# Modulation and key contraction in quarters, and outside products placed behind the next key products, in a two-mixer diffusion block

## The chip, the cores and the metric

The kernel runs on all 8 cores of one Trainium2 chip. Each core computes 32 of the 256 output tokens, reads its own stream of weights from HBM, and talks to no other core. The metric is the device time of the slowest core in microseconds (us).

## The reference

One layer with batch 1, 256 latent tokens, 256 context tokens and width 2048:

```
shift, scale, gate = split(silu(c) @ w_ada + b_ada)          # for x; the same with c_ctx for the context
h   = rms_norm(x) * (1 + scale) + shift                      # 512 tokens with the context
a_q, a_i, a_ff, a_fb, a_g, b_q, b_k, b_v, b_rf, b_rb, b_g, m_a, m_b = split(h @ w_in)
o_a = two-way gated linear recurrence (16 heads, 128 x 128), gates from a_ff, a_fb
o_b = two-way gated linear attention (4 heads, 256 x 512), column-major order,
      decay = log_sigmoid(rank-16 product + bias) / 16, keys b_k, queries b_q
y   = sigmoid(m_a) * (norm(o_a) * silu(a_g)) @ w_pa + sigmoid(m_b) * (norm(o_b) * silu(b_g)) @ w_pb
out = rms_norm(x + gate * (y @ w_out))
```

Every scan of the latent tokens starts from the final state of the context scan. All arithmetic is float32. The large key products are split: a weight tile and the hidden state are each written as a high and a low part, and three products of parts (high-high, high-low, low-high) are summed.

## The kernel before

**The stream.** All weights come as 256 tiles of 1 MB in one fixed order, `STREAM`, issued by SyncE on one queue into ring buffers (`RING` = 5 until late in the kernel). A tile is issued when the buffer that `PLACES` gives it has been released: a unit (`M`) when TensorE has used it, a key tile (`K`) when VectorE has written the low part of its second half (`lo_done`). SyncE waits for the releases in order.

**Units.** `GROUPS` names the contractions over the 32 own tokens. A unit is one tile of such a group (`group_unit`, L680 and L665): eight or sixteen matmul records into one of two PSUM banks. `mod0` and `mod1` are the halves of the modulation (shift and scale), 16 units each; then 8 units `bq`, 16 `aq`, and so on.

**The head.** Units 0 to 39. At unit 8 the tokens, normalised, are transposed into `xT` (L890), two feature tiles per unit. When a half of the modulation is complete, ScalarE copies it, TensorE turns it (`modT`, L690), VectorE adds the biases, and for each of the half's 8 feature tiles VectorE and ScalarE apply the modulation (L1303, L1016), ScalarE writes the high part `h_hi` (L1020) and VectorE the low part `h_lo` (L1279). ScalarE splits key tiles into `w_hi` (`split_hi`, L986), VectorE into `w_lo` (`split_lo`, L1247), in two buffers each.

**Keys of the second mixer.** There are `B_TILES` = 8 key tiles. `key_half` (L852 to L855) contracts half of the 16 feature tiles for one of them: 24 matmuls over 512 tokens. The first halves run in the head among units 20 to 35 and are kept in `k_part`; the second halves run in steps 0 to 7. `rank_half` (L866) makes the low-rank products in the same two halves. After the second of them GpSimd clears and fetches the decay weights, ScalarE copies and VectorE splits them (L1330).

**Steps.** 40 steps follow: 0 to 7 for the second mixer's keys, 8 to 39 for the gate keys of the first mixer (two `key_half` each). A step has 3 units (4 in six steps that come later) and its `side_steps`. For key tile i of the second mixer: `tp` (turn, L756) at step i+1; `pm` (column order, L762) and `z` (decay products, L772) at step i+2; `out` (products of the own queries with all outside keys, L781) at step i+`OUT_STEP` = i+3; `outT` turns each pair of them. Between `z` and `out` lies a chain: ScalarE makes absolute value, Relu, Exp and Ln (`decays`, L1107 to L1118), GpSimd adds (L604), ScalarE takes exponentials (L1124 to L1126), and VectorE scans twice (`outside_b`, L1368 to L1396). ScalarE's Relu into buffer d waits until VectorE has released it (`f_used`). From step 11 the levels of the second mixer follow (`lev`), later the sums `g`.

In a step TensorE issues its key products, the units with `z` ahead of the last one, and then all other side steps. VectorE and ScalarE handle step k-1's results in their iteration k, `split_hi` and `split_lo` first.

**The tail.** After step 39 come the remaining 50 units (`ai`, `pa`, `out` and two more) with the first mixer's last levels and weighted sums.

Of the kernel before, what the change touches and what calls it, by code (L numbers as in the profile page):

```python
# [7 lines left out]
F32 = mybir.dt.float32  # L8
# [10 lines left out]
P = 128  # L19
# [49 lines left out]
GROUPS = (("mod0", 16), ("mod1", 16), ("bq", 8), ("aq", 16), ("bg", 16), ("gate", 16), ("mb", 16), ("ag", 16),  # L69
          ("ma", 16), ("bv", 16), ("pb", 16), ("ai", 16), ("pa", 16), ("out", 16))  # L70

M_BANK = dict(zip([name for name, _ in GROUPS], (0, 1, 0, 1, 0, 1, 0, 1, 0, 1, 1, 0, 1, 0)))
# [7 lines left out]
M_HEAD = FIRST_UNIT["aq"]  # L80
K_STEPS = B_TILES + 2 * A_HEADS
OUT_STEP = 3
LEV_STEP = OUT_STEP + B_TILES
# [6 lines left out]
def units_in(k):  # L90

    return 4 if G_STEP <= k < G_STEP + G_STEPS else 3
# [10 lines left out]
KEY_HALVES = B_TILES // 2  # L103

HALVES_AT = [KT + i for i in (4, 7, 10, 12, 14, 16, 18, 19)]
KEYS_COME = [KT + i for i in (1, 7, 11, 16)]
# [7 lines left out]
STREAM.append(("K", KEY_HALVES))  # L114
for _k in range(K_STEPS):

    if _k < B_TILES and _k % 2:
        STREAM.append(("K", KEY_HALVES + (_k + 1) // 2))
    elif _k > B_TILES:
        STREAM.append(("K", _k))  # L120
    if _k < B_TILES and _k % 2 == 0:
        USED_UP.append((None, ("K", KEY_HALVES + _k // 2)))
    elif _k >= B_TILES:
        USED_UP.append((None, ("K", _k)))
# [13 lines left out]
PARTS_EARLY = sum(u < 2 * KT for u in HALVES_AT)  # L138
# [40 lines left out]
def splits(k):  # L179

    if k <= B_TILES:
        return [B_TILES + 1 + k] if k else []
    return [2 * k, 2 * k + 1] if k < K_STEPS else []
# [8 lines left out]
def side_steps(k):  # L192

    todo = []
    if k == 0:
        todo += [("bqT",), ("rankT",)]
# [6 lines left out]
    if OUT_STEP + 2 <= k <= LEV_STEP and (k - OUT_STEP) % 2 == 0:  # L203
        todo.append(("outT", (k - OUT_STEP) // 2 - 1))
    if OUT_STEP <= k < LEV_STEP:
        todo.append(("out", k - OUT_STEP))
# [23 lines left out]
ALL_STEPS = [[("modT", 0), ("modT", 1)]] + [side_steps(k) for k in range(K_STEPS)] + [LAST_STEPS]  # L230
# [63 lines left out]
def build_program():  # L294
# [27 lines left out]
    with ExitStack() as stack:  # L322
# [75 lines left out]
        first = ExitStack()  # L398
        xT = sb("xT", [P, KT, SLOTS], F32, first)
# [75 lines left out]
        gain_used, bgk_neg_done = sem("gain_used"), sem("bgk_neg_done")  # L475
        part_done, bk_read, rank_read = sem("part_done"), sem("bk_read"), sem("rank_read")
# [47 lines left out]

        def low_of(eng, t):

            return eng.tensor_tensor(sc_lo[:, t, :], sc_a[:, t, :], sc_hi[t].bitcast(F32), ALU.subtract)
# [14 lines left out]
        def _(sp):  # L542
            for n, (slot, _, content) in enumerate(PLACES):
# [27 lines left out]
        def _(pool):  # L571
# [4 lines left out]
            def own_hidden(part):  # L576

                at = slice(part * KT // 2, (part + 1) * KT // 2)
                pool.wait_ge(h32_done, (part + 1) * KT // 2)
# [4 lines left out]
            pool.wait_ge(m_used, 2 * KT - RING)  # L584
# [5 lines left out]
            own_hidden(1)  # L590

            pool.wait_ge(h_done, KT)
            pool.wait_ge(rank_done, 2)
# [16 lines left out]
            for n, (what, dst) in enumerate(((B_GAIN, row_b), (A_GAIN, row_a), (X_OWN, x_own),  # L610
# [5 lines left out]
                if what == FINAL:  # L616

                    pool.wait_ge(half_used, 2 * K_STEPS - 1)
# [11 lines left out]
        def _(pe):  # L630
            def group_unit(u):
# [3 lines left out]
                if kt == 0:  # L635
                    if M_BEFORE[name]:
                        pe.wait_ge(m_read[M_BANK[name]], M_BEFORE[name])
                    if name in ("mod0", "mod1", "gate"):
# [8 lines left out]
                    elif name != "ai":  # L647
                        pe.wait_ge(own_done, 2)
                elif name == "bq" and kt == KT // 4:
                    pe.wait_ge(own_done, 2)  # L650
# [9 lines left out]
                elif name == "bq":  # L660
                    for part in range(2):
                        k = 2 * kt + part
                        at = part * (UNIT // 2)
                        for j in range(4):
                            mm = pe.matmul(bank[j * OWN:(j + 1) * OWN, 0:B_DK], h_own[:, k, :],  # L665
                                           w[:, at + j * B_DK:at + (j + 1) * B_DK], start=k == 0, stop=k == KT - 1)
                else:
                    for j in range(4):
                        if name in ("mod0", "mod1"):
                            lhs = c32[:, kt, :]  # L670
                        elif name == "gate":
# [56 lines left out]
            def side(step):  # L728
                kind, i = step[0], (step[1] if len(step) > 1 else None)
                if kind in ("bqT", "aqT", "obT", "oaT", "yT"):  # L730
                    turn_quarters(step, {"bqT": 3, "aqT": 4, "obT": 5, "oaT": 6, "yT": 7}[kind], 2 if kind == "bqT" else 4)
# [112 lines left out]
            def key_half(n, dst, half, first_slot=0):  # L844

                pe.wait_ge(lo_done, n + 1)
                for i in range(KT // 2):
                    kt = half * (KT // 2) + i
                    if n == 0:
                        pe.wait_ge(h_done, kt + 1)  # L850
                    hi, lo = w_hi[n % 2][:, i * P:(i + 1) * P], w_lo[n % 2][:, i * P:(i + 1) * P]
                    pe.matmul(dst, hi, h_hi[:, kt, first_slot:SLOTS], start=n < 2 * B_TILES and i == 0 or kt == 0,  # L852
                              stop=False)
                    pe.matmul(dst, hi, h_lo[:, kt, first_slot:SLOTS], start=False, stop=False)  # L854
                    mm = pe.matmul(dst, lo, h_hi[:, kt, first_slot:SLOTS], start=False,  # L855
                                   stop=n < 2 * B_TILES and i == KT // 2 - 1 or kt == KT - 1)
                mm.then_inc(half_used, 1)

            def rank_half(part):  # L860

                pe.wait_ge(wr_here, 16)
                pe.wait_ge(h_hi_done, (part + 1) * KT // 2)
                for kt in range(part * KT // 2, (part + 1) * KT // 2):
                    j = kt % 4
                    mm = pe.matmul(ps["a"][j * 2 * RANK:(j + 1) * 2 * RANK, :], wr_raw[:, kt * 2 * RANK:(kt + 1) * 2 * RANK],  # L866
                                   xT[:, kt, :], start=kt < 4, stop=kt >= KT - 4)
                mm.then_inc(rank_done, 1)

            XT_AT = 8  # L870
            for u in range(HALVES_AT[-1] + 1):
                if u in HALVES_AT:
                    n = HALVES_AT.index(u)
                    if n >= 2:
                        pe.wait_ge(part_done, n - 1)
                    else:
                        pe.wait_ge(xT_read, KT)
                    key_half(n, ps_k[n % 2][:, :], 0)
                    if n == 0:
                        rank_half(0)  # L880
                group_unit(u)
                for kt in range(2 * (u - XT_AT), 2 * (u - XT_AT) + 2):
# [997 lines left out]
```

## Time and profile before

| | |
|---|---|
| median of 3 runs | 905.62 us (901.7 to 918.51) |
| profiled execution | 902.79 us; span 900.8 us on its slowest core (887.2 to 900.8) |
| TensorE matmul busy | 782.6 us, 87% |
| VectorE, ScalarE, GpSimd busy | 409.6, 255.7, 57.6 us |
| granted TensorE clock, mean of the slowest core | 0.956 |
| moved by DMA | 277.41 MB, mean 308 GB/s |

Busy times are shares of the whole span; the stages have different limits, so they are read stage by stage. The clock is given as a share of the full 2.4 GHz. PE is TensorE, DVE VectorE, ACT ScalarE, POOL GpSimd, SP SyncE. L12 is line 12 of the kernel. In a timeline row the bracket gives the idle time just before the instruction and what ended it.

### The profile page before, as it was taken

Reading aid. Unit: us, or ns where it says so; the run is one execution under the profiler, and the core shown is the slowest. Engines: PE = TensorE matmul, PEld = TensorE weight load, DVE = VectorE, ACT = ScalarE, POOL = GpSimd, SP = SyncE. Lnnn points to the kernel's source line nnn. Section 1 sums busy time; section 2 is a strip of 40 time slices with the busy share of each in tenths; the row PEclk is TensorE's granted clock in tenths of the full one; section 3 lists DMA queues with packets and bytes.
Section 4 is the critical chain, followed back from the end, with each engine's and each line's share of the span. In section 5 each row is a group of like instructions: output and inputs, shape, how many; then the busy total and the mean of one; then the engine's idle time right before and its main releaser. Section 6 shows DMA issues by size and latency. Waiting matters only on the chain.

```text
span 900.8 us, 15155 instructions; the slowest of 8 cores (887.2 to 900.8 us)
## 1 busy us (share of the span) xinstructions
PE 782.6 (87%) x5453; PEld 528.8 (59%) x5453; DVE 409.6 (45%) x944; ACT 255.7 (28%) x416; POOL 57.6 (6%) x64
## 2 busy tenths in 40 slices
PE   1475899787989999999988999999999996999764
PEld 0032466454648667777766777677777783677210
DVE  1205115134766768888534344345456557332001
ACT  2226115226766621221213222212322211111100
POOL 1000010202111200000000000000000012400000
PEclk9997999999999989999999999999999997999886
DMA  9999999999797879989997797999999998999995
GB/s 271 338 335 339 314 322 333 280 333 329 245 320 224 267 269 338 288 300 317 306 314 252 271 323 269 308 337 326 325 334 342 311 360 282 336 343 341 316 342 217
DMA packets 39208, 277.41 MB, mean 308 GB/s; under 512 B 4752, under 2 KB 5088, under 8 KB 5856
## 3 DMA queue, kind: packets, MB, share of 16 engines
q1 hardware_dynamic: 37152, 268.71, 88.6%
q10 hardware_dynamic: 720, 4.21, 1.6%
q0 software_dynamic: 1264, 3.53, 1.3%
q8 instruction: 45, 0.74, 0.3%
q14 instruction: 27, 0.22, 0.1%
HBM read 276.17 MB, written 0.26 MB: 307 GB/s over the span
## 4 chain that ended last, share of the span: by engine, by line
PE 54%; DMA 33%; DVE 3%; ACT 3%; issue 2%; ACTq 1%; DVEq 1%; SPq 1%; POOL 0%; POOLq 0%
DMA raw<-weights 29%; PE bank L680 11%; PE bank L852 11%; PE bank L854 10%; PE bank L855 10%; DMA raw_late<-weights 4%; PE bank L657 2%; PE bank L705 2%; PE bank L700 2%; PE bank L701 1%; PE bank L715 1%; ACT w_hi L986 1%; DVE w_lo L1247 1%; PE bank L724 1%; SPq L561 1%
## 5 line engine op out<-in xcount | busy, mean ns | idle before, releaser
L852 PE MATMUL bank<-h_hi,w_hi 128*128 128x512 f32 (+1 forms) x640 | 244.2, 382 | 12.3 <-DVE w_lo L1247 12.3
L854 PE MATMUL bank<-h_lo,w_hi 128*128 128x512 f32 (+1 forms) x640 | 239.2, 374 | 0.0
L855 PE MATMUL bank<-h_hi,w_lo 128*128 128x512 f32 (+1 forms) x640 | 238.7, 373 | 0.0
L1247 DVE TENSOR_TENSOR w_lo<-raw,w_hi 128x1024 fp32r<-128x1024 f32 x76 | 91.3, 1223 | 184.6 <-ACT w_hi L986 184.4
L986 ACT ACTIVATE w_hi<-raw 128x1024 fp32r<-128x1024 f32 x76 | 78.7, 1055 | 291.4 <-DMA raw<-weights 262.2
L852 PEld LDWEIGHTS bank<-h_hi,w_hi 128*128 128x128 f32 x640 | 123.2, 192 | 39.1 <-issue 24.3
L855 PEld LDWEIGHTS bank<-h_hi,w_lo 128*128 128x128 f32 x640 | 122.6, 192 | 16.3
L854 PEld LDWEIGHTS bank<-h_lo,w_hi 128*128 128x128 f32 x640 | 122.8, 192 | 14.8
L680 PE MATMUL bank<-raw,small 128*32 128x512 f32 x256 | 44.2, 786 | 49.3 <-DMA raw<-weights 39.4
L680 PE MATMUL bank<-raw,h_own 128*32 128x512 f32 x616 | 73.3, 597 | 6.8 <-DMA raw<-weights 6.8
L680 PEld LDWEIGHTS bank<-raw,small 128*32 128x32 f32 x256 | 6.8, 121 | 74.9 <-issue 74.9
L680 PEld LDWEIGHTS bank<-raw,h_own 128*32 128x32 f32 x616 | 16.7, 109 | 45.4 <-issue 45.3
L680 PE MATMUL bank<-raw,e_state 128*32 128x512 f32 x168 | 26.2, 727 | 3.8 <-DMA raw<-weights 1.9
L604 POOL TENSOR_TENSOR a_state<-a_state,b_state 128x512 f32<-128x512 f32 x16 | 20.5, 1303 | 120.8 <-ACT b_state L1118 120.8
L623 POOL TENSOR_TENSOR h_sum_a<-h_hi,h_lo 128x512 f32<-128x512 f32 x16 | 20.4, 1309 | 98.2 <-PE bank L855 80.9
L1215 ACT ACTIVATE w_hi<-bank 128x512 fp32r<-128x512 f32 x16 | 9.6, 598 | 57.1 <-PE bank L715 57.1
L626 POOL DMA_DIRECT2D e_state<-rows x4 | 2.2, 540 | 365.3 <-DVEq L1629 165.7
L1083 ACT ACTIVATE a_state<-bank 128x384 f32<-128x384 f32 (+1 forms) x32 | 17.4, 544 | 16.1 <-PE bank L855 10.9
L1712 DVE TENSOR_TENSOR w_lo<-bank,w_hi 128x512 fp32r<-128x512 f32 x16 | 11.1, 692 | 22.5 <-ACT w_hi L1215 22.2
L1530 DVE TENSOR_TENSOR a_state<-a_state 128x352 f32<-128x352 f32 (+1 forms) x32 | 18.9, 592 | 2.5
L724 PE MATMUL bank<-small,b_state 128*128 128x128 f32 x128 | 18.2, 289 | 0.7 <-ACT b_state L1170 0.7
L680 PE MATMUL bank<-raw_late,e_state 128*32 128x512 f32 x104 | 15.7, 688 | 3.1 <-DMA raw_late<-weights 3.1
(259 smaller groups left out, 894.2 us busy)
## 6 DMA issues: line engine op xcount, KB each, us to landing
raw<-weights SPq DMA_DIRECT2D x211, 1024.0 KB, 11.6
b_state<-weights SPq DMA_DIRECT2D x21, 1024.0 KB, 13.0
raw_late<-weights SPq DMA_DIRECT2D x18, 1024.0 KB, 14.8
a_state<-weights SPq DMA_DIRECT2D x6, 1024.0 KB, 13.3
xs<-tokens ACTq DMA_DIRECT2D x4, 1024.0 KB, 23.9
e_state<-rows POOLq DMA_DIRECT2D x5, 256.0 KB, 9.0
e_state<-level_masks_b POOLq DMA_DIRECT2D x1, 448.0 KB, 9.0
b_state<-decay_weights POOLq DMA_DIRECT2D x6, 64.0 KB, 7.9
```

The lines of the kernel that those rows point to most:

```text
L604: pool.tensor_tensor(fB[n % 2], fB[n % 2], zab[n % 2], ALU.add).then_inc(lf_ready, 1)
L623: pool.tensor_tensor(h_sum_a[:, kt, :], h_hi[:, kt, :].bitcast(F32), h_lo[:, kt, :].bitcast(F32), ALU.add).then_inc(tail_sum, 1)
L657: mm = pe.matmul(bank[j * OWN:(j + 1) * OWN, i * P:(i + 1) * P], g_a[kt % SUMS][:, head * OWN:(head + 1) * OWN], w[:, head * P:(head + 1) ...
L680: mm = pe.matmul(bank[j * OWN:(j + 1) * OWN, :], lhs, w[:, j * CH:(j + 1) * CH], start=kt == 0, stop=kt == KT - 1)
L700: pe.matmul(bank[:, :], hi, sc_hi[t], start=t == 0, stop=False)
L724: mm = pe.matmul(bank[:, 0:P], hT[kt % 2][:, t * P:(t + 1) * P], sc_b[:, t, :], start=t == 0, stop=t == TILES - 1)
L852: pe.matmul(dst, hi, h_hi[:, kt, first_slot:SLOTS], start=n < 2 * B_TILES and i == 0 or kt == 0, stop=False)
L854: pe.matmul(dst, hi, h_lo[:, kt, first_slot:SLOTS], start=False, stop=False)
L855: mm = pe.matmul(dst, lo, h_hi[:, kt, first_slot:SLOTS], start=False, stop=n < 2 * B_TILES and i == KT // 2 - 1 or kt == KT - 1)
L986: act.activation(w_hi[half][:, :], w[:, half * (UNIT // 2):(half + 1) * (UNIT // 2)], ACT.Copy).then_inc(hi_done, 1)
L1247: dve.tensor_tensor(w_lo[half][:, :], raw[slot][:, half * (UNIT // 2):(half + 1) * (UNIT // 2)], w_hi[half][:, :].bitcast(F32), ALU.subtra ...
L1530: dve.tensor_tensor(e[:, 0:o0], e[:, 0:o0], k[:, 0:o0], ALU.mult).then_inc(kk_read, 1)
```

## The change

The modulation is cut into four groups, `mod0` to `mod3`, of 8 units, each for a quarter of the features; the tile layout becomes that of `bq` (two feature tiles side by side, 256 columns a matmul). Each is turned, applied and split for 4 feature tiles. The keys are contracted in quarters: `key_quarter(p)` does 12 matmuls for one key tile and 4 feature tiles. The key tiles of the stream are rearranged so that one holds a quarter of the features for four tiles. 24 of the 32 quarters run in the head, as 12 pairs, and one `rank_quarter` with each quarter; 8 run in steps 0 to 7, with the last `rank_quarter` in step 0. VectorE adds the middle quarters to `k_part` (`keys_sum`, 16 times). `xT` moves so that it doesn't share memory with `k_part`.

The head ends after two units of `bq`; the other six go to steps 0 and 1. Step 2 has four units, step 7 two, and odd steps 9 to 19 four. The turn of `bq` moves to step 2, the turn of `aq` by one step. The token loads go from ScalarE's queue to the front of SyncE's, and the tokens are transposed behind units 1 to 4. The decay weights are taken in ScalarE's and VectorE's iteration 1 rather than ahead of the steps.

`OUT_STEP` becomes 4: `out` and `outT` of a step run directly behind its key products (behind the first half of them from step 8), where they ran at the end of the step before. `LEV_STEP` stays 11.

```
-GROUPS = (("mod0", 16), ("mod1", 16), ("bq", 8), ("aq", 16), ...
+GROUPS = (("mod0", 8), ("mod1", 8), ("mod2", 8), ("mod3", 8), ("bq", 8), ("aq", 16), ...
-M_HEAD = FIRST_UNIT["aq"]
+QUARTERS = 4
+MOD_UNITS = KT // 2
+M_HEAD = FIRST_UNIT["bq"] + 2
-OUT_STEP = 3
-LEV_STEP = OUT_STEP + B_TILES
+OUT_STEP = 4
+LEV_STEP = OUT_STEP + B_TILES - 1
 def units_in(k):
-    return 4 if G_STEP <= k < G_STEP + G_STEPS else 3
+    if k == 2 or G_STEP <= k < G_STEP + G_STEPS:
+        return 4
+    if k == B_TILES - 1:
+        return 2
+    return 4 if k % 2 and B_TILES < k < G_STEP - 1 else 3
-HALVES_AT = [KT + i for i in (4, 7, 10, 12, 14, 16, 18, 19)]
-KEYS_COME = [KT + i for i in (1, 7, 11, 16)]
+HALVES_AT = [MOD_UNITS * (q + 1) + i for q in range(QUARTERS - 1) for i in (2, 4, 6, 9)]
+KEYS_COME = [MOD_UNITS * (q + 1) + i for q in range(QUARTERS - 1) for i in (0, 4)] + [MOD_UNITS * QUARTERS]
...
-    if _k < B_TILES and _k % 2:
-        STREAM.append(("K", KEY_HALVES + (_k + 1) // 2))
+    if _k == 1:
+        STREAM.append(("K", B_TILES - 1))
+    elif _k == B_TILES - 1:
+        STREAM.append(("K", B_TILES))
...
 def splits(k):
     if k <= B_TILES:
-        return [B_TILES + 1 + k] if k else []
+        return [13 + k // 2] if k and k % 2 == 0 else []
...
         def _(sp):
+            for t in range(TILES):
+                sp.dma_start(xs[:, t, :], x_d[t]).then_inc(x_here[t], 16)
...
+            def key_quarter(p):
+                q, m = divmod(p, B_TILES)
+                n, j = divmod(p, 2)
+                dst = ps_k[j][:, :]
+                if j == 0:
+                    pe.wait_ge(lo_done, n + 1)
+                if p < 2:
+                    pe.wait_ge(xT_read, KT)
+                elif p < B_TILES + 2:
+                    pe.wait_ge(part_done, p - 1)
+                elif p < 3 * B_TILES + 2:
+                    pe.wait_ge(sum_done, p - B_TILES - 1)
+                else:
+                    pe.wait_ge(bk_read, p - 3 * B_TILES - 1)
+                for i in range(KT // QUARTERS):
+                    kt = q * (KT // QUARTERS) + i
+                    if m == 0:
+                        pe.wait_ge(h_done, kt + 1)
...
+                    pe.matmul(dst, hi, h_hi[:, kt, :], start=i == 0, stop=False)
+                    pe.matmul(dst, hi, h_lo[:, kt, :], start=False, stop=False)
+                    mm = pe.matmul(dst, lo, h_hi[:, kt, :], start=False, stop=i == KT // QUARTERS - 1)
+                mm.then_inc(part_used, 1)
...
                 if k < B_TILES:
-                    key_half(B_TILES + k, dst, 1)
+                    key_quarter(3 * B_TILES + k)
+                    if k == 0:
+                        rank_quarter(QUARTERS - 1)
+                    outside_of(k)
                     for n, u in enumerate(STEP_UNITS[k]):
                         if n == len(STEP_UNITS[k]) - 1:
                             decays_of(k)
...
                         if half == 0:
+                            outside_of(k)
                             decays_of(k)
...
+            def keys_sum(p):
+                m = p % B_TILES
+                dve.wait_ge(part_used, p + 1)
+                if p < 2 * B_TILES:
+                    dve.wait_ge(part_done, m + 1)
+                dve.tensor_tensor(k_part[m], ps_k[m % 2][:, :], k_part[m], ALU.add).then_inc(sum_done, 1)
...
+                if kt == k0 + 1:
+                    split_lo(4 * q)
+                h_low(k0 + per - 1)
+                if q >= 2:
+                    dve.drain()
+                    keys_sum(B_TILES * q - 2)
+                    keys_sum(B_TILES * q - 1)
+                split_lo(4 * q + 1)
...
+                if k == 1:
+                    decay_weights()
```

## Rows read from the trace of the kernel before

**Rows 1.** Stages: length, busy PE, PEld, DVE, ACT, POOL, then clock, DMA share, GB/s

```profile
0.00:49.00 49.00, 16.51 (x72) 2.08 (x72) 7.15 (x15) 11.56 (x14) 2.99 (x9) 1.00 0.96 307
49.00:169.40 120.40, 97.23 (x616) 55.70 (x609) 31.31 (x69) 44.22 (x74) 9.95 (x16) 0.93 0.99 321
...
207.00:272.00 65.00, 56.71 (x364) 34.26 (x363) 42.66 (x138) 45.57 (x88) 12.65 (x10) 0.97 0.92 296
272.00:337.00 65.00, 62.22 (x391) 46.66 (x390) 45.71 (x128) 35.66 (x59) 8.93 (x8) 0.92 0.77 251
337.00:459.00 122.00, 117.65 (x841) 89.11 (x839) 88.82 (x174) 23.03 (x33) 1.07 (x2) 1.00 0.92 309
...
753.00:885.00 132.00, 110.80 (x1071) 66.17 (x1069) 34.37 (x67) 15.95 (x34) 11.00 (x9) 0.89 1.00 337
```

**Rows 2.** Timeline of ScalarE and VectorE, decays: start, duration, line, idle before

```profile
207.09 0.69 ACT L1107 ACTIVATE b_state<-bank,cols 128x512 f32<-128x512 f32 x1 [0.32 <-issue]
...
214.10 0.06 DVE L1368 MEMSET b_state<- 128x1 f32 x1 [4.37 <-ACT a_state L1126]
...
219.75 0.69 ACT L1111 ACTIVATE a_state<-bank,cols 128x512 f32<-128x512 f32 x1 [0.97 <-DVE b_state L1388]
...
264.33 0.06 DVE L1368 MEMSET b_state<- 128x1 f32 x1 [3.90 <-ACT a_state L1126]
...
274.90 0.43 DVE L1369 TENSOR_TENSOR_SCAN b_state<-b_state,cols 128x128 f32<-128x128 f32 x1 [0.76 <-ACT a_state L1126]
```

**Rows 3.** Timeline of TensorE, steps 7 and 10

```profile
266.29 1.13 PE L762 MATMUL bank<-perm_s,b_state 128*128 128x256 f32 x4
...
270.69 0.64 PE L781 MATMUL bank<-b_state 128*32 128x128 f32 x16 [2.94 <-DVE b_state L1396]
...
316.98 1.08 PE L781 MATMUL bank<-b_state 128*32 128x128 f32 x16 [2.78 <-DVE b_state L1396]
```

**Rows 4.** Timeline of TensorE in the head

```profile
47.97 1.94 PE L680 MATMUL bank<-raw,small 128*32 128x512 f32 x8 [0.90 <-DMA raw<-weights]
...
49.84 1.97 PE L890 MATMUL bank<-ident_s,xs 128*128 128x128 f32 x8
...
88.98 0.63 PE L852 MATMUL bank<-h_hi,w_hi 128*128 128x512 f32 x1
...
90.26 0.63 PE L852 MATMUL bank<-h_hi,w_hi 128*128 128x512 f32 x1
...
99.30 0.50 PE L852 MATMUL bank<-h_hi,w_hi 128*128 128x512 f32 x1
...
104.97 1.92 PE L680 MATMUL bank<-raw,small 128*32 128x512 f32 x16
...
161.00 1.90 PE L866 MATMUL bank<-xT,e_state 128*32 128x512 f32 x16
```

**Rows 5.** Timelines of TensorE and VectorE behind the second modulation turn

```profile
142.80 0.66 PE L690 MATMUL bank<-ident_s,small 128*128 128x128 f32 x4
...
146.61 0.69 DVE L1279 TENSOR_TENSOR h_lo<-xT,h_hi 128x512 fp32r<-128x512 f32 x1 [0.36 <-ACT h_hi L1020]
...
150.89 0.68 DVE L1279 TENSOR_TENSOR h_lo<-xT,h_hi 128x512 fp32r<-128x512 f32 x1
...
152.01 0.68 DVE L1279 TENSOR_TENSOR h_lo<-xT,h_hi 128x512 fp32r<-128x512 f32 x1
```

**Rows 6.** Costliest groups, and DMA issues, from the page: busy, mean ns; landing us

```profile
L1247 DVE TENSOR_TENSOR w_lo<-raw,w_hi 128x1024 fp32r<-128x1024 f32 x76 | 91.3, 1223 | 184.6 <-ACT w_hi L986 184.4
...
L1712 DVE TENSOR_TENSOR w_lo<-bank,w_hi 128x512 fp32r<-128x512 f32 x16 | 11.1, 692 | 22.5 <-ACT w_hi L1215 22.2
...
raw<-weights SPq DMA_DIRECT2D x211, 1024.0 KB, 11.6
```

**Rows 7.** Timeline of TensorE, units of step 12

```profile
344.12 2.78 PE L680 MATMUL bank<-raw,cols 128*32 128x512 f32 x24
```

**Rows 8.** Timeline of VectorE, split of the decay weights

```profile
181.54 2.28 DVE L1330 TENSOR_TENSOR gk<-b_state,gk 32x2048 fp32r<-32x2048 f32 x1 [10.27 <-ACT gk L1072]
```

More of the change, by code:

```diff
@@ L194, in side_steps @@
     todo = []
+    if OUT_STEP + 2 <= k <= OUT_STEP + B_TILES and (k - OUT_STEP) % 2 == 0:
+        todo.append(("outT", (k - OUT_STEP) // 2 - 1))
+    if OUT_STEP <= k < OUT_STEP + B_TILES:
+        todo.append(("out", k - OUT_STEP))
     if k == 0:
-        todo += [("bqT",), ("rankT",)]
+        todo.append(("rankT",))
+    if k == end_step("bq") + 1:
+        todo.append(("bqT",))
     if k == 1:
@@ L857, in key_half @@
[L857 to L860 removed]
+                    hi, lo = w_hi[n % 2][:, i * P:(i + 1) * P], w_lo[n % 2][:, i * P:(i + 1) * P]
+                    pe.matmul(dst, hi, h_hi[:, kt, first_slot:SLOTS], start=kt == 0, stop=False)
+                    pe.matmul(dst, hi, h_lo[:, kt, first_slot:SLOTS], start=False, stop=False)
+                    mm = pe.matmul(dst, lo, h_hi[:, kt, first_slot:SLOTS], start=False, stop=kt == KT - 1)
+                mm.then_inc(half_used, 1)
@@ L881, in _ @@
                 group_unit(u)
-                for kt in range(2 * (u - XT_AT), 2 * (u - XT_AT) + 2):
+                for kt in range(4 * (u - XT_AT), 4 * (u - XT_AT) + 4):
                     if 0 <= kt < KT:
@@ L909, in decays_of, with outside_of @@
                     if step[0] == "z":
+                        side(step)
+            def outside_of(k):
+                for step in side_steps(k):
+                    if step[0] in ("outT", "out"):
                         side(step)
@@ L935, in _ @@
                 for step in side_steps(k):
-                    if step[0] != "z":
+                    if step[0] not in ("z", "outT", "out"):
                         side(step)
@@ L976, in _ @@
             act.dma_start(cc, cc_d).then_inc(c_here, 16)
-            for t in range(TILES):
-                act.dma_start(xs[:, t, :], x_d[t]).then_inc(x_here[t], 16)
             def split_hi(n):
@@ L1173, in group_out @@
                 act.drain()
-                if name == "aq":
+                if name == "bq":
+                    bank = group_filled(act, name)
+                    act.activation(m_tmp[:, 0:B_DK], bank[:, 0:B_DK], ACT.Copy)
+                    act.drain().then_inc(tmp_ready, 1)
+                elif name == "aq":
                     bank = group_filled(act, name)
@@ L1197, in group_out @@
                     inverse_root(a_rstd, a_rstd, P)
-            ends = {end_step(name): name for name in ("aq", "bg", "gate", "mb", "ag", "bv", "ma")}
+            ends = {end_step(name): name for name in ("bq", "aq", "bg", "gate", "mb", "ag", "bv", "ma")}
             for k in range(K_STEPS + 1):
@@ L1280, in h_low @@
                                   ALU.subtract).then_inc(h_done, 1)
-            for part in range(2):
-                k0 = part * KT // 2
-                turned = [[4, 2], [1, 4]]
-                after_read(dve, ("modT", part))
+            def keys_sum(p):
[4 more added lines that the diff above has]
+                dve.tensor_tensor(k_part[m], ps_k[m % 2][:, :], k_part[m], ALU.add).then_inc(sum_done, 1)
+            for q in range(QUARTERS):
+                per = KT // QUARTERS
+                k0 = q * per
+                turned = [[2, 2], [1, 2]]
+                after_read(dve, ("modT", q))
                 for w in range(2):
@@ L1298, in _ @@
                 dve.wait_ge(xT_read, KT)
-                if part == 0:
-                    split_lo(0)
-                for kt in range(k0, k0 + KT // 2):
+                for kt in range(k0, k0 + per):
                     for at in (slice(0, CTX0), slice(OWN0, SLOTS)):
@@ L1847 @@
             elif i < B_TILES:
-                half, pair = divmod(i, KEY_HALVES)
-                stream[n] = tiles["bk"][2 * pair:2 * pair + 2].reshape(2, P, 2, UNIT // 2)[:, :, half].transpose(
+                q, four = divmod(i, 2)
+                stream[n] = tiles["bk"][4 * four:4 * four + 4].reshape(4, P, QUARTERS, CH)[:, :, q].transpose(
                     1, 0, 2).reshape(P, UNIT)
```

245 lines of the change are left out of this document (113 added, 132 removed).

## The prediction

> **What bounds the kernel now.** I read the stages first, by busy time, clock and DMA share [rows 1]. From 753 to 885 us the transfers run at a share of 1.00 and 337 GB/s while TensorE is busy 111 of 132 us: the tail is bound by weights, and whatever the steps ahead of it win, the tail passes on in full, since the bytes left over at the end of the steps are the same. From 337 to 459 us TensorE is busy 117.7 of 122 us: bound by matmuls. The loss lies ahead of 337 us. Up to 169 us the DMA is full (0.96 and 0.99) and the order of the stream sets the pace; from 207 to 337 us its share is only 0.92 and 0.77, while TensorE loses 8 us in one stage and runs at a mean clock of 0.92 in the other. That is the stretch in which the second mixer's decays pass from ScalarE over GpSimd to VectorE. Next I read the timelines. One decay tile follows another 10.57 us later [rows 2] (264.33 to 274.90): ScalarE's second Relu waits until VectorE's scan has released the buffer (219.75, after 0.97 us of waiting), and VectorE can start its next tile only when ScalarE and GpSimd have finished it. On TensorE, products with outside keys wait 2.94 us for VectorE at the end of step 7 [rows 3].
>
> Profiled time is 902.79 us, span 900.8; the sum is made against 902.8. The median of the runs, 905.62, is 0.3% above it; I give the result on the profiled base.
>
> **Part 1, the head.** Bytes don't change: 256 megabyte tiles and the four token tiles before and after. The token loads go to the front of SyncE's queue; their transposes begin right behind the ninth modulation unit (47.97, then 49.84 us [rows 4]), so they lay ahead of it before as well and only the order changes. Afterwards one key tile lies ahead of it: 1.05 MB at 307 GB/s, 3.4 us, so 51.4, and with the unit (1.9) and its turn (0.4) the first quarter is turned at 53.7 us. I take the transposes of the tokens at nothing: they fill TensorE's waits for units two to nine; uncovered, eight pairs at 1.97 us would be 15.8.
>
> A quarter then costs on the path: from the turn to the first low part 3.8 us (143.46 to 147.30), three more at 1.12 each [rows 5], one low split 1.22, and the sum that frees the PSUM bank 0.69 [rows 6] with its drain: 9.5 us before the quarter's first key products. The last pair of the quarter before (5.7) and one unit lie inside that time. After it come three pairs of quarters at 5.67 us (99.30 to 104.97), half of a 1.90 us rank pass [rows 4], seven units at 0.93 (2.78 for three) [rows 7], and a turn of 0.4: 34.4 us. So 35.4 us a quarter, where ten tiles at 321 GB/s [rows 1] are 32.7: TensorE's chain, not the stream, sets this pace. Three quarters put the fourth turn at 159.9 us.
>
> The sixteen new key sums are 11 us of VectorE. Two per quarter are on the path (counted); the others lie under a pair of 5.67 us. If that cover were gone, each costs 0.7.
>
> **Part 2, steps 0 to 7.** Step 0 waits for the fourth quarter: 9.5, half a pair 2.8, rank 0.95, 0.7 for the clock: the ranks are done at 173.9 us. Before, they were done at 162.9 (161.00 + 1.90), and the decay weights, which GpSimd fetches only after that, were split by 183.8 (181.54 + 2.28) [rows 8], 20.9 us later. This is the wait that is late next: 194.8. VectorE stands in its decay-weight call until then, and behind it are queued a key addition and the split of the rank products; estimated as four of the 0.69 us passes over 512 columns [rows 6], 2.9 us with their drains: the first decay matmul starts at 197.7 us. ScalarE takes the turned queries ahead of that tile now, some 2.5 us: 200.2. Before, it began that tile at 207.09, and VectorE at 214.10 [rows 2], 7.0 us later. So VectorE starts its first tile at 207.2 instead of 214.1.
>
> Four periods of 10.57 give 42.3 us. One wait comes in: the first pair of gate keys now stands in the stream at step 7, but ScalarE splits it in step 6, ahead of the fourth tile's decays. It is issued when step 5's second unit is used, and a weight tile takes 11.6 us to landing [rows 6]. The bounds are 0 (landed in time) and 11; with two transfers in flight rather than five I take 5. Behind this wait stand the decays, and VectorE and TensorE wait for those. Moving the outside products behind the next key products takes VectorE's tile end off TensorE's path, but the permutation of the next tile is late next: it starts at 266.29, 2.0 us into VectorE's tile [rows 2, 3], and step 7 can't end before about 3.2 us. Step 8 starts at 207.2 + 42.3 + 5 + 3.2 = 257.7 us, where it started at 272.0 (270.69, the products' 0.64 and a turn of 0.66 [rows 3, 5]). **Gain 14.3 us.** Halved key work (2.8 instead of 5.7 us a step) isn't itself worth eight times 2.8, since the decay period outlasts a step's matmuls.
>
> **Part 3, steps 8 to 20.** Six units that stood ahead of step 8 now go into six odd steps. Steps 8 to 11 take 65 us at clock 0.92 [rows 1]. The wait of 2.78 us at 316.98 [rows 3] goes, with the slow matmuls behind it (1.8 as above), two units and the second turn of queries come in (2.5): gain 2. In steps 12 to 20 (122 us, TensorE 117.7) four units are 3.7 us of matmuls: 125.7. The stream needs 40 tiles, 41.9 MB: 124 us at 337 and 131 at 321 GB/s. With five buffers of lead I take 128: **6 us given back.** The remaining steps and the tail keep their work, their queue and their bytes.
>
> Sum: 902.8 − 14.3 − 2 + 6 = 892.5; rounded down for the parts costed from the pessimistic side (the clock, the landing), 891 us.
>
> **A rule weighed against the trace.** The clock fell wherever TensorE had waited: 0.92 in the stage that opens behind a 2.94 us wait and has another like it in its middle [rows 1, 3]. The Trainium skill, TensorE: Matmul & The Clock Gate, section "HAM oscillation — how this bites in real kernels", says that gaps between bursts put the array back to its lower clock, and every burst pays again. By that rule each of four quarters pays; with its full price in place of the 1.0 taken here the sum would be 894. Taken further it is the slow rival below.
>
> **The rivals.** *Head at the stream's pace* (0.2): sums and splits hide, each quarter takes 32.7 us, 8 less in all; the gate keys land in time (−5) and steps 12 to 20 follow TensorE (−2): 876. For it speaks the share of 0.99 up to 169 us; against it the chain of single rows above, which leaves 9.5 us ahead of each quarter.
>
> *The gain is given back by the fuller steps* (0.2): if steps 12 to 20 get no more than the 296 GB/s of the ring-paced stage from 207 us, 41.9 MB take 142 us, 14 more than taken: 905, no change. For it: five buffers and transfers of 11.6 us. Against it: 309 GB/s there already at a share of 0.92, 321 and 337 in the full stages.
>
> *The head at the lower clock* (0.1), slower: the quartered products are shorter bursts between units and waits. A pair at 1.2 GHz is 24 times 0.43, 10.2 instead of 5.7 us, 4.6 more, on the path in the head. From the third of twelve pairs the gain is gone; from the seventh the kernel is over 2% slower; with eight, 928 us. Against it: the clock is 0.93 from 49 to 169 us with the old gaps. The page named above states the rule behind it; its price here is from the rows.
>
> That the change doesn't do what it says is the case within the forecast's upper part: key work leaves the steps, but the decays set the pace there, and nothing is won by it.
>
> **How the numbers follow.** Forecast 0.5, its own range 880 to 901 (quarters 34.4 to 36.2, the landing 0 to 11, the stream 124 to 131); 876 with 0.2; 905 with 0.2; 928 with 0.1. From 868 to 911 all but the slow case and the outermost ends are held. Two per cent, about what a measurement of this kernel can tell from no change, lies at 884.7 and 920.9: faster takes the first rival and a fifth of the forecast, 0.3; slower most of the last, 0.08; the rest 0.62.
>
> **What would show it.** In the profile after: the fourth turn near 160 us (152 for the first rival); the decay weights split near 195, with VectorE idle before; VectorE's first decay tile at 207 and a spacing of 10.6 with one of about 15; ScalarE waiting for a weight tile in step 6; step 8 near 258; steps 12 to 20 in 128 us at a DMA share near 1.0; the outside products without a wait; the clock in the head over 0.9. The prediction is wrong if the decay weights turn out not to be late, or if the fuller steps cost as much as step 8 wins.

## The result, and the profile after

The changed kernel takes **964.92 us** (median of 4 runs, 959.28 to 998.37) against 905.27 us for the kernel before, beside it: a ratio of **1.065**, interval 1.058 to 1.072. All ratios here leave out executions that the chip slowed, whatever the kernel, such as the ones of 998.37 and 918.51 us. The change is slower, where 891 us was forecast with a range of 868 to 911. A second measurement of the same pair gave 1.067 (below). The profiled execution has a span of 963.8 us on its slowest core (all cores 941.4 to 963.8), where the span before was 900.8: 63.0 us more.

The stages of the kernel after, at the same clock times as [rows 1] (length, busy TensorE, weight loads, VectorE, ScalarE, GpSimd, then granted clock, DMA share, GB/s):

```profile
49.00:169.40 120.40, 102.31 (x710) 69.53 (x711) 42.10 (x90) 34.56 (x55) 5.51 (x10) 0.88 0.87 281
207.00:272.00 65.00, 42.68 (x254) 22.69 (x253) 29.47 (x102) 34.81 (x69) 10.01 (x8) 0.87 0.80 261
272.00:337.00 65.00, 42.28 (x244) 28.47 (x245) 30.61 (x96) 33.83 (x58) 7.54 (x6) 0.82 0.48 161
337.00:459.00 122.00, 107.06 (x723) 79.90 (x724) 84.54 (x169) 25.90 (x40) 3.60 (x4) 0.91 0.80 270
```

From 207 to 337 us TensorE is busy for 85 of 130 us where it was 119, and the transfers run at half share in the second half. No engine and no queue is full there, so the engines must be waiting for one another. The units of a step are a good milestone for how far a core has come (timeline of TensorE, units of steps 8, 12 and 20):

```profile
299.42 2.78 PE L698 MATMUL bank<-raw,h_own 128*32 128x512 f32 x24
...
381.31 2.78 PE L698 MATMUL bank<-raw,cols 128*32 128x512 f32 x24
...
515.80 1.92 PE L698 MATMUL bank<-raw,h_own 128*32 128x512 f32 x16
```

Before, the same units started at 282.26, 344.12 [rows 7] and 453.95 us. So 17.2 us are lost up to step 8, 20.0 in steps 8 to 11 and 24.7 from there to step 20: 61.9 of the 63.0 us. The tail passes it on, as the prediction had it.

**Where the first loss sits.** VectorE's decay tiles in the kernel after (in brackets the idle time before, and what ended it):

```profile
216.97 0.42 DVE L1412 TENSOR_TENSOR_SCAN b_state<-b_state,cols 128x128 f32<-128x128 f32 x1 [6.34 <-ACT a_state L1149]
...
231.25 0.06 DVE L1411 MEMSET b_state<- 128x1 f32 x1 [5.37 <-PE bank L780]
...
246.04 0.06 DVE L1411 MEMSET b_state<- 128x1 f32 x1 [6.61 <-PE bank L780]
...
265.57 0.42 DVE L1412 TENSOR_TENSOR_SCAN b_state<-b_state,cols 128x128 f32<-128x128 f32 x1 [7.98 <-PE bank L780]
...
281.22 0.06 DVE L1411 MEMSET b_state<- 128x1 f32 x1 [6.96 <-PE bank L780]
```

The same tiles before, between the 214.10 and 264.33 of [rows 2]:

```profile
225.08 0.06 DVE L1368 MEMSET b_state<- 128x1 f32 x1 [1.25 <-ACT a_state L1126]
...
238.18 0.06 DVE L1368 MEMSET b_state<- 128x1 f32 x1 [3.03 <-ACT a_state L1126]
...
249.23 0.06 DVE L1368 MEMSET b_state<- 128x1 f32 x1 [1.23 <-ACT a_state L1126]
```

The spacing is 14.3 to 19.5 us where it was 11.0 to 15.1: the five tiles take 64.3 us from first to last instead of 50.2. These 14.0 us and the later first tile (216.97 against 214.10) are 16.9 of the 17.2 us lost up to step 8. From the second tile on VectorE no longer waits for ScalarE's exponentials but for L780, which is `pm`, TensorE's permutation of the keys. TensorE in turn:

```profile
239.58 1.08 PE L799 MATMUL bank<-b_state 128*32 128x128 f32 x16 [5.49 <-DVE b_state L1396]
...
244.77 1.13 PE L780 MATMUL bank<-perm_s,b_state 128*128 128x256 f32 x4
...
257.84 0.45 PE L809 MATMUL bank<-ident_s,own_turn 128*128 128x128 f32 x1 [8.97 <-DVE b_state L1396]
...
264.30 1.13 PE L780 MATMUL bank<-perm_s,b_state 128*128 128x256 f32 x4
...
274.40 1.08 PE L799 MATMUL bank<-b_state 128*32 128x128 f32 x16 [6.00 <-DVE b_state L1396]
```

L799 are the moved outside products, L809 their turn, and both wait for VectorE's L1396, the copy of the permuted keys. Read together, the two sets of rows are a ring: each engine waits for the other in turn. `outside_b` of tile m overwrites what the products of tile m-1 read, so it begins with

```
                if d == 0 and m:
                    bank_filled(dve, ("out", m - 1))
```

(`d` is the direction of the scan.) `out`, `outT` and `pm` of one step share a PSUM bank and one signal, which only the last of them sends. Before, `out` ended the step. Now it stands at the step's front and one step later, and the signal comes with `pm`, at the step's end. So VectorE's tile waits for the end of TensorE's step, and TensorE's next step can't write the bank until VectorE has come to its copy. The waits of 200 to 340 us, grouped (total us, times, longest):

```profile
DVE b_state L1411 <- PE bank L780: 42.1, 5, 12.3
...
PE bank L809 <- DVE b_state L1396: 14.9, 2, 9.0
...
PE bank L799 <- DVE b_state L1396: 12.7, 3, 6.0
...
ACT w_hi L1021 <- DMA raw<-weights: 9.4, 1, 9.4
```

Before, TensorE's three waits ahead of the outside products were 8.8 us in this stretch, and VectorE's waits at L1368 were all for ScalarE (14.9 us). ScalarE's wait for a weight tile is not new: it had six of them before, 30.3 us.

### The profile page after: what moved, and what is told of

Read it like the earlier page. It is cut to its first block, busy times and chain, and to the rows that moved or that the text cites. A ratio compares the mean times of both kernels' runs of the same rounds, so it can differ in the third digit from the quotient of the medians.

```text
span 963.8 us, 15790 instructions; the slowest of 8 cores (941.4 to 963.8 us)
## 1 busy us (share of the span) xinstructions
PE 799.2 (83%) x5709; PEld 551.3 (57%) x5709; DVE 424.3 (44%) x972; ACT 257.4 (27%) x420; POOL 58.0 (6%) x66
## 4 chain that ended last, share of the span: by engine, by line
PE 55%; DMA 24%; DVE 9%; DVEq 3%; issue 3%; ACT 3%; ACTq 2%; SPq 1%; POOL 0%; POOLq 0%
DMA raw<-weights 20%; PE bank L698 10%; PE bank L868 9%; PE bank L870 8%; PE bank L869 8%; DMA raw_late<-weights 3%; PE bank L685 3%; DMA xs<-tokens 2%; DVE w_lo L1276 2%; PE bank L894 2%; PE bank L677 2%; PE bank L723 2%; PE bank L895 2%; PE bank L896 2%; PE bank L718 1%
## 5 line engine op out<-in xcount | busy, mean ns | idle before, releaser
L868 PE MATMUL bank<-h_hi,w_hi 128*128 128x512 f32 (+1 forms) x512 | 196.1, 383 | 30.0 <-DVE w_lo L1276 30.0
L869 PE MATMUL bank<-h_lo,w_hi 128*128 128x512 f32 (+1 forms) x512 | 192.2, 375 | 0.0
L870 PE MATMUL bank<-h_hi,w_lo 128*128 128x512 f32 (+1 forms) x512 | 191.9, 375 | 0.0
L868 PEld LDWEIGHTS bank<-h_hi,w_hi 128*128 128x128 f32 x512 | 101.5, 198 | 45.0 <-issue 34.3
L698 PE MATMUL bank<-raw,h_own 128*32 128x512 f32 x616 | 78.0, 630 | 6.1 <-DMA raw<-weights 6.1
L685 PE MATMUL bank<-raw,small 128*32 128x256 f32 x512 | 37.9, 434 | 38.6 <-DMA raw<-weights 38.6
L894 PE MATMUL bank<-h_hi,w_hi 128*128 128x512 f32 x128 | 54.6, 427 | 8.1 <-DVE a_state L1317 4.8
L896 PE MATMUL bank<-h_hi,w_lo 128*128 128x512 f32 x128 | 52.3, 409 | 0.0
L895 PE MATMUL bank<-h_lo,w_hi 128*128 128x512 f32 x128 | 52.3, 409 | 0.0
L685 PEld LDWEIGHTS bank<-raw,small 128*32 128x32 f32 x512 | 16.5, 119 | 55.9 <-issue 49.7
L894 PEld LDWEIGHTS bank<-h_hi,w_hi 128*128 128x128 f32 x128 | 25.7, 201 | 17.6 <-issue 12.7
```

Of the source, the lines that this page charges most:

```text
L685: mm = pe.matmul(bank[j * OWN:(j + 1) * OWN, 0:B_DK], (h_own if name == "bq" else c32)[:, k, :], w[:, at + j * B_DK:at + (j + 1) * B_DK], ...
L698: mm = pe.matmul(bank[j * OWN:(j + 1) * OWN, :], lhs, w[:, j * CH:(j + 1) * CH], start=kt == 0, stop=kt == KT - 1)
L868: pe.matmul(dst, hi, h_hi[:, kt, first_slot:SLOTS], start=kt == 0, stop=False)
L894: pe.matmul(dst, hi, h_hi[:, kt, :], start=i == 0, stop=False)
L895: pe.matmul(dst, hi, h_lo[:, kt, :], start=False, stop=False)
L896: mm = pe.matmul(dst, lo, h_hi[:, kt, :], start=False, stop=i == KT // QUARTERS - 1)
```

## The experiments

Theory A: the moved products, by their shared signal and bank, make VectorE's tile and TensorE's step run one after the other. Theory B: the fuller odd steps 9 to 19 starve the five buffers. Theory C: the quartered head itself is dearer than thought. Ratios are to the kernel before, run beside on the same chip; its median was 897.58 us for the next four runs, 903.64 for the four after them, 902.79 for the three after those and 901.72 for the last.

**The products back in their old place**, the rest as changed.

```
-OUT_STEP = 4
-LEV_STEP = OUT_STEP + B_TILES - 1
+OUT_STEP = 3
+LEV_STEP = OUT_STEP + B_TILES
...
-                    outside_of(k)
...
-                    if step[0] not in ("z", "outT", "out"):
+                    if step[0] != "z":
```

> The changed kernel with the outside products back at the end of the step before (OUT_STEP 3), all else kept. Theory A (the moved products share one PSUM bank's signal with the permutation, so VectorE's next decay tile waits for the end of a step, and steps 2 to 11 stretch): about 40 of the 60 us lost come back, 920 to 930 us, step 8 starts near 260 to 268 us and steps 8 to 11 take about 65. Theory B (the quartered head and the fuller steps cost it all): 955 to 965, step 8 still near 281.

928.41 us, **1.035** (1.028 to 1.041). VectorE's tiles start at 213.74, 224.34, 235.53, 254.46, 265.03 and 275.63 us, 10.6 to 11.2 apart but for one gap of 18.9; two rows of its timeline:

```profile
224.34 0.06 DVE L1409 MEMSET b_state<- 128x1 f32 x1
...
235.53 0.06 DVE L1409 MEMSET b_state<- 128x1 f32 x1 [2.69 <-ACT a_state L1147]
```

The releaser is ScalarE, as before. The move therefore costs 0.03 on top of the rest of the change, about half of the loss. The units say where the other half is: those of steps 8, 12 and 20 start at 281.02, 345.76 and 475.88 us, 1.2 us earlier, 1.6 later and 21.9 later than before. So 20.3 us are lost between steps 12 and 20. The key products of step 8 start at 271.97 us (271.68 before), not at 260 to 268: with the products back, the quarters win nothing up to there.

**The move alone**, on the kernel before.

```
-OUT_STEP = 3
+OUT_STEP = 4
...
                     key_half(B_TILES + k, dst, 1)
+                    outside_of(k)
...
                         if half == 0:
+                            outside_of(k)
```

> The kernel before with only the outside products moved behind the next step's first key products. Theory A: slower by 30 to 50 us, 935 to 955, with VectorE's first scan of a tile waiting for the permutation on TensorE. Theory B: the move is harmless or helps, 895 to 905.

937.24 us, **1.045** (1.040 to 1.051), with the whole old head in place: theory A. VectorE's timeline:

```profile
224.98 0.06 DVE L1376 MEMSET b_state<- 128x1 f32 x1 [5.37 <-PE bank L762]
...
242.31 0.06 DVE L1376 MEMSET b_state<- 128x1 f32 x1 [8.01 <-PE bank L762]
...
259.83 0.06 DVE L1376 MEMSET b_state<- 128x1 f32 x1 [8.21 <-PE bank L762]
```

L762 is `pm` here. The wait is the same and the spacing is 14.7 to 17.7 us: the move makes it, and needs no quarters for it.

**A signal of its own for the moved products**, in the changed kernel: VectorE no longer waits for the end of the step.

```
-                    if step in SIGNALS:
-                        mm.then_inc(done_of(step), 1)
+                    mm.then_inc(done_of(step) if step in SIGNALS else out_used, 1)
...
-                    bank_filled(dve, ("out", m - 1))
+                    if ("out", m - 1) in SIGNALS:
+                        bank_filled(dve, ("out", m - 1))
+                    else:
+                        dve.wait_ge(out_used, m)
```

> The changed kernel, but the outside products count up a semaphore of their own, and VectorE's next decay tile waits for that instead of for the bank's signal, which comes only with the permutation at the end of the step. Theory A: as with the products put back, 920 to 935 us, decay tiles 10.6 to 13 us apart. If only the bank itself is the trouble (products wait until VectorE has read the permutation before): 945 to 965. Theory B: 955 to 965.

940.54 us, **1.042** (1.035 to 1.050). Two of VectorE's tiles and two waits of TensorE:

```profile
224.31 0.06 DVE L1413 MEMSET b_state<- 128x1 f32 x1 [1.68 <-ACT a_state L1148]
...
235.17 0.06 DVE L1413 MEMSET b_state<- 128x1 f32 x1 [2.68 <-ACT a_state L1148]
```

```profile
252.05 0.45 PE L808 MATMUL bank<-ident_s,own_turn 128*128 128x128 f32 x1 [10.96 <-DVE b_state L1395]
...
264.53 0.65 PE L799 MATMUL bank<-b_state 128*32 128x128 f32 x16 [2.14 <-DVE b_state L1395]
```

Without the shared signal the first tiles are 10.6 and 10.9 us apart again and their releaser is ScalarE: the first half of the ring is gone with the signal alone. The other half, TensorE's wait for the bank, stays (10.96 us behind the late key tile). The time lies between what theory A and the bank alone were given; it may be the bank that puts this run 0.007 above the one with the products back, but those two intervals overlap, and a bank of its own for `out` was not tried.

**The six units early**: in steps 2 to 7, with three in odd steps 9 to 19, the products moved as in the change.

```
-    if k == 2 or G_STEP <= k < G_STEP + G_STEPS:
-        return 4
-    if k == B_TILES - 1:
-        return 2
-    return 4 if k % 2 and B_TILES < k < G_STEP - 1 else 3
+    return 4 if 2 <= k < B_TILES or G_STEP <= k < G_STEP + G_STEPS else 3
```

> The changed kernel with the six extra units in steps 2 to 7 (four units each, step 7 too), and three in the odd steps 9 to 19. Theory B's second half (four-unit steps starve the five buffers): steps 12 to 20 fall from 151 to about 122 us, and since steps 2 to 7 have idle transfers the whole falls by 20 to 29, to 936 to 945. If the fuller steps are slow for another reason (what the stretched second mixer leaves behind): 955 to 965.

945.68 us, **1.055** (1.050 to 1.060). Its units of step 12 start at 383.59 and those of step 20 at 497.30: 113.7 us, where the changed kernel took 134.5 and the kernel before 109.8. So theory B holds as well, and names the third loss. In part the six units cost the time ahead of step 8 instead: its units start at 306.08 us (299.42 in the changed kernel), and the ratio falls only from 1.066 (mean of two measurements) to 1.055. That the ring of five buffers is what starves was not tried with another depth.

**The changed kernel again**, beside the next three.

> The changed kernel unaltered, on the chip of the three others: 1.06 to 1.07 of the kernel before.

965.72 us, **1.067** (1.060 to 1.075).

**Products back and units early together**, and **own signal and units early together**.

> The changed kernel with both undone: outside products back at the end of the step, and the six extra units in steps 2 to 7 instead of odd steps 9 to 19. Theory: the two costs add up (products about 0.03 of the time, fuller late steps about 0.02), so the ratio to the kernel before is 0.99 to 1.01, and steps 12 to 20 take 122 to 126 us. Rival: the quartered head itself is dear (its waits leave TensorE at the lower clock): 1.02 or more.

> The changed kernel with the outside products left behind the next key products, but with a semaphore of their own, and the six extra units in steps 2 to 7. If the signal was all that was wrong with the move: as e5 or 3 us less, 0.99 to 1.01. If the products' place costs something besides (they wait until VectorE has read the permutation of the step before, out of the same bank): 1.01 to 1.03.

919.84 us, **1.016** (1.007 to 1.024), and 924.01 us, **1.021** (1.010 to 1.032). Both lie above the 0.99 to 1.01 that the two causes alone would give; the second fits the 1.01 to 1.03 of a place that costs something besides. Undone alone, the products gave 0.031 and the units 0.011; together they give 0.050, 0.008 more than the sum, which is within what these ratios can tell. With its own signal the moved products show no gain over the old place. In the first of these two, ScalarE's wait in step 6 had grown from the 9.4 us of the changed kernel:

```profile
259.35 1.06 ACT L1015 ACTIVATE w_hi<-raw 128x1024 fp32r<-128x1024 f32 x1 [20.13 <-DMA raw<-weights]
```

**The first gate keys' tile one step earlier in the stream**, on top of products back and units early.

```
-    elif _k == B_TILES - 1:
+    elif _k == B_TILES - 2:
         STREAM.append(("K", B_TILES))
```

> As e5, and the first pair of gate keys one step earlier in the stream (step 6 instead of 7). Theory: the gap of 18.9 us between two of VectorE's decay tiles, where ScalarE waits for that tile, shrinks toward 11, 4 to 8 us less than e5 and all of it kept, 0.98 to 1.0. Rival: the tile then holds one of five buffers for a step longer and the units behind it come later: no change.

907.41 us, **1.006** (1.003 to 1.009): not the 0.98 to 1.0 of the theory, but 0.010 less. The wait fell from 20.13 to 7.98 us:

```profile
247.30 1.06 ACT L1015 ACTIVATE w_hi<-raw 128x1024 fp32r<-128x1024 f32 x1 [7.98 <-DMA raw<-weights]
```

What is left of the loss against the kernel before may lie in the head. Two of its stages (columns as above):

```profile
49.00:90.00 41.00, 31.53 (x226) 20.35 (x226) 10.25 (x22) 12.74 (x20) 0.59 (x1) 0.82 0.88 280
...
130.00:170.00 40.00, 35.75 (x247) 25.21 (x246) 18.07 (x36) 12.10 (x19) 0.62 (x1) 0.96 0.85 278
```

In these two stretches the kernel before moved 337 and 310 GB/s; 41 us by 57 GB/s and 40 us by 32 are 3.6 MB, 11 us at 337 GB/s by estimate, more than the 5 us that are left.

**Half of the six units behind step 8** (steps 2 to 4 and 8 to 10), and **four of them** (2, 3 and 8 to 11), both on top of the run at 1.006. The edit of the first; the second has (2, 3, 8, 9, 10, 11).

```
-    return 4 if 2 <= k < B_TILES or G_STEP <= k < G_STEP + G_STEPS else 3
+    return 4 if k in (2, 3, 4, 8, 9, 10) or G_STEP <= k < G_STEP + G_STEPS else 3
```

> The kernel with the products back, the six units early and the first gate keys' tile in step 6 ran at 1.006 of before. Its stream is full from 210 to 250 us (share 1.00, 333 GB/s) and has slack from 290 to 370 us (0.89 and 0.75). Here three of the six units stand in steps 2 to 4 and three in steps 8 to 10, none in steps 12 to 20. Theory A (what is left is the place of the units in the stream): the first gate keys' tile lands sooner, ScalarE's wait for it falls from 8.0 us by about three tiles' time at 333 GB/s, 9 us at most, step 8 starts some 5 us earlier, and steps 8 to 11 take the three units into their idle share: ratio 0.997 to 1.002. Theory B (what is left is lost in the quartered head, share 0.88 and 0.85 there, and bytes not moved there are missing whatever comes later): 1.004 to 1.010.

> As the one before, with two of the six units in steps 2 and 3 and four in steps 8 to 11. Theory A: ratio 0.995 to 1.002, with ScalarE's wait for the first gate keys' tile at 0 to 2 us and step 8 starting before 270 us. Theory B: 1.004 to 1.010. Steps 10 and 11 then bring ten tiles for the five buffers; if fullness per pair of steps is what counts, as in steps 12 to 20 of the changed kernel (9 tiles in some 33 us, about 285 GB/s), this run loses about 3 us against the other: 1.006 to 1.010.

906.69 us, **1.005** (1.003 to 1.008), and 908.26 us, **1.006** (1.004 to 1.009). ScalarE's wait fell to 3.51 and 2.11 us, and nothing came of it: theory A of these expectations fails, theory B's ranges hold, and between these three places of the units no difference can be told.

**The pairs of key quarters one unit later in the head**, so that one more unit lies between a quarter's turn and its first products.

```
-... for i in (2, 4, 6, 9)]
+... for i in (3, 5, 7, 9)]
```

> The kernel at 1.006 with every pair of key quarters in the head one unit later, so that one more unit lies between a quarter's turn and its first key products. Theory A (TensorE's chain sets the head's pace: 36 to 37 us a quarter where ten tiles at 321 GB/s take 32.7, and TensorE stands 2.65 us ahead of the first quarter's products): each quarter wins about the time of a unit, 0.9 us, the fourth turn comes 2 to 4 us sooner, ratio 1.002 to 1.005. Theory B (the stream's releases set it, since a weight tile is released only when its unit or its second half is used, and that is later here for the key tiles): no gain or a loss, 1.006 to 1.012.

901.36 us, **0.999** (0.997 to 1.002), better than the 1.002 to 1.005 that the chain was given. First and fourth turn, in this kernel and then in the one it starts from:

```profile
53.68 0.69 PE L704 MATMUL bank<-ident_s,small 128*128 128x128 f32 x2
...
156.56 0.43 PE L704 MATMUL bank<-ident_s,small 128*128 128x128 f32 x2
```

```profile
54.08 0.69 PE L704 MATMUL bank<-ident_s,small 128*128 128x128 f32 x2
...
164.63 0.69 PE L704 MATMUL bank<-ident_s,small 128*128 128x128 f32 x2
```

A quarter takes 34.3 us instead of 36.9, and its DMA share from 49 to 90 us is 0.98 instead of 0.88. So theory A holds against theory B: the head's pace hung on TensorE's chain, and the chain could be covered. Theory C thus holds in part, with some 0.007. The gain of 2.6 us a quarter is more than the 0.9 of one unit, and what makes up the rest was not settled.

**Both together**: later pairs, and units in steps 2 to 4 and 8 to 10.

> The later pairs of the run at 0.9994 together with the units of the run at 1.005 (three in steps 2 to 4, three in steps 8 to 10). With the later pairs the fourth turn came at 156.6 us and step 8 started near 269 us, but the stretch from 290 to 330 us showed a share of 0.72 and ScalarE still waited 7.1 us for the first gate keys' tile. If the head's eight microseconds were lost again because the units ahead of step 8 fill the stream there (share 1.00 from 210 to 250 us), three of them behind step 8 bring step 8 to 263 to 266 us and the ratio to 0.990 to 0.997. If the stretch behind step 8 takes back what is brought to it, as in the changed kernel, the ratio stays at 0.998 to 1.004.

901.20 us, **0.9995** (0.998 to 1.001). Step 8's key products start at 265.01 us, within the 263 to 266 expected, but the ratio stays where the second theory had it. No version beats the kernel before by more than its interval. In the run at 0.999 the units of steps 8, 12 and 20 start 4.6, 3.3 and 2.7 us earlier than before, and its profiled span is 898.6 against 900.8 us; in this last run the units of steps 8 and 12 start 8.2 and 4.1 us earlier. About half of what the quarters win ahead of step 8 is given back behind it. Which wait takes it there was not settled.

## Why the prediction was wrong

**The step that failed** is in part 2: "Moving the outside products behind the next key products takes VectorE's tile end off TensorE's path". It followed the products and not their signal. VectorE waits for `out` of the tile before at the start of each tile; that wait was never late before, so no row showed it, and the move made it the last of all. The prediction did name the permutation as late next and priced it at 3.2 us, once. It is in the ring every step: from the first to the fifth tile there are 64.3 us (216.97 to 281.22) where four periods and the landing were put at 47.3, 17.0 more, and it goes on through steps 8 to 11, where a gain of 2 was forecast and 20.0 were lost. Undoing the move gives back 0.031 of the time, 28 us; doing it alone costs 0.045. No rival had this mechanism.

**A period read from its shortest case.** The 10.57 us are one of the spacings before, and the least: from 214.10 on they are 10.98, 13.10, 11.05, 15.10 and 10.57 us. Four of them took 50.2 us and were put at 42.3. The longest held a wait for a weight tile already, of the kind that the prediction adds as new:

```profile
255.98 1.06 ACT L986 ACTIVATE w_hi<-raw 128x1024 fp32r<-128x1024 f32 x1 [5.14 <-DMA raw<-weights]
```

So 2.9 of the 14.3 us forecast for step 8 (50.2 less 47.3) came from this reading. With the products back the four spacings are 51.3 us (213.74 to 265.03).

**The second term: steps 12 to 20.** Forecast 6 us given back, bounds 2 to 9; measured 24.7 (134.5 against 109.8 between the units of step 12 and of step 20), and 20.3 with the products back (130.1). The rival of the fuller steps had the right mechanism with 20 us. Taking the units out gives 0.011 in the changed kernel and 0.019 with the products back. An odd and an even step now use nine tiles, and with five buffers they came at 276 GB/s (381 to 516 us, share 0.81), below the 296 that the rival took. TensorE waits for a late tile's split once in every pair of steps, 12.6 us in four waits where it was 4.2, and its clock in the stretch is 0.91 instead of 1.00. The rows of before spoke of it: 0.92 and 309 GB/s with eight tiles a pair [rows 1].

**The third: the landing of the first gate keys.** Forecast 5 us from bounds of 0 and 11; the wait measured 9.4. In the run that moved the tile, a wait shorter by 12.2 us (20.13 to 7.98) gave 0.010 of the time.

**The head.** The fourth turn was forecast to end at 159.9 us and ended at 166.4; the decay weights were split by 202.0 (194.8), the first decay matmul came at 206.3 (197.7), the first tile at 217.0 (207.2). A quarter took 37.1 us instead of 35.4. The chain ahead of a quarter's first products was right where it was full: in the third and fourth quarter they start 9.5 and 9.6 us behind the turn. What it left out stands at a quarter's end, where TensorE waits for the last weight tile ahead of the turn while the transfers are not full (share 0.91, 0.91 and 0.79 from 49, 90 and 130 us on):

```profile
89.30 1.94 PE L685 MATMUL bank<-raw,small 128*32 128x256 f32 x16 [3.18 <-DMA raw<-weights]
...
127.59 1.93 PE L685 MATMUL bank<-raw,small 128*32 128x256 f32 x16 [3.92 <-DMA raw<-weights]
...
164.97 1.07 PE L685 MATMUL bank<-raw,h_own 128*32 128x256 f32 x16 [1.81 <-DMA raw<-weights]
```

```profile
60.86 0.76 PE L894 MATMUL bank<-h_hi,w_hi 128*128 128x512 f32 x1 [3.16 <-DVE w_lo L1276]
...
64.76 0.40 PE L894 MATMUL bank<-h_hi,w_hi 128*128 128x512 f32 x1
```

The slow rival needed seven pairs of twelve at the lower clock; the mean from 49 to 169 us was 0.88, so it is not what happened.

**What held:** that the decay weights come late, 20.5 us behind the ranks (20.9 forecast); 10.6 us as the least spacing of decay tiles (three of five with the products back); ScalarE's wait for a weight tile in step 6; the tail. Whether the halved key work in the steps is worth anything by itself was not tried alone. The rival "doesn't do what it says", filed under the forecast's upper part, is where the last five versions ended: 0.999 to 1.006.

Sum for steps and runs: 1.066 for the changed kernel, less 0.031 (products back), 0.019 (units early), 0.010 (key tile early), 0.007 (pairs later) is 0.999. It closes by itself, since each difference is taken from the run before it, and each carries an uncertainty of some 0.004 to 0.01; in another order the parts come out otherwise (0.011 for the units alone).

## What to carry to other kernels

When a step is moved, move its signal in your head as well: list who waits for its end (here VectorE, before overwriting what it reads), and ask at which instruction that end is now announced when the signal is shared with later work in the same bank. A wait that was never late leaves no row in the profile, so it is found in the code and not in the trace. Take a period as the mean of all its rows, not from one pair of them. And count tiles per pair of steps against the ring before loading units onto steps: one tile more in eight took about a fifth more time here (109.8 to 134.5 us, or 130.1 with the products back).

## What the runs showed of the hardware

The granted clock fell in the stretches where TensorE's waits grew: 0.92 before and 0.82 after from 272 to 337 us (busy 62.2 and 42.3 of 65), 1.00 and 0.91 from 337 to 459 us (busy 117.7 and 107.1 of 122); these are the same times, though not the same steps. A single wait of a few us did it here:

```profile
424.27 0.76 PE L868 MATMUL bank<-h_hi,w_hi 128*128 128x512 f32 x1 [4.23 <-DVE w_lo L1276]
424.83 0.63 PE L869 MATMUL bank<-h_lo,w_hi 128*128 128x512 f32 x1
```

